# An attention unit's transposes and values one slot later, and two weight blocks loaded in the last group

### What is the reference?

```python
p = x @ lp['w_in']
p_att, p_rw = p[..., :ATT_COLS], p[..., ATT_COLS:]
q, k, v = split_cols(p_att, ATT_SIZES)          # 1024, 128, 128 columns
q = rope(q.reshape(B, T, ATT_HEADS, HEAD_DIM), pos)
k = rope(k.reshape(B, T, ATT_KV_HEADS, HEAD_DIM), pos)
...
s = jnp.einsum('bnqkgd,bnskd->bnkgqs', qc, kb, preferred_element_type=jnp.float32) * ATT_SCALE
s = jnp.where(valid[None, :, None, None, None, :], s, -jnp.inf)
p = sink_softmax(s, sinks.astype(jnp.float32).reshape(ATT_KV_HEADS, ATT_GROUP, 1))
o = jnp.einsum('bnkgqs,bnskd->bnqkgd', p.astype(v.dtype), vb)

def sink_softmax(s, sink):
    m = jnp.maximum(jnp.max(s, -1), sink)
    p = jnp.exp(s - m[..., None])
    den = jnp.sum(p, -1) + jnp.exp(sink - m)
    return p / den[..., None]
```

### Which lines change?

In the list of slots the transposes of a unit move from one to two slots behind its scores, and the values from two to three; the list is one slot longer. The blocks of `wab` are placed one further round (block 4 in place 0, block b in place b+1), and blocks 4 and 0 are loaded at the start of unit 5 of the last group's eight; blocks 1 and 2, and then 3, are loaded where four blocks, and then block 4, were loaded before. What is computed stays the same.

```diff
--- before.py
+++ after.py
@@ -323,7 +323,7 @@
     place = {}
     for x in AUNITS:
         place[x] = max(len(place), start.get(x[0], -7) + 7)
-    end = max(place.values()) + 3
+    end = max(place.values()) + 4
     for i in range(end):
         for x, p in place.items():
             if i == p:
@@ -337,10 +337,10 @@
             if s0 <= i < s0 + 4:
                 put(i, ("q", t, i - s0))
         for x, p in place.items():
-            if i == p + 1:
+            if i == p + 2:
                 put(i, ("tr", x))
         for x, p in place.items():
-            if i == p + 2:
+            if i == p + 3:
                 put(i, ("pv", x))
         for t, s0 in start.items():
             if i == s0 + 2:
@@ -998,7 +998,7 @@
             pb, free = att_ring(t).take(("kv", t))
             for w in s.need("pe", ("wab", 4), *ready, *free): pe.wait_ge(*w)
             for kc in range(16):
-                r_ = mm(pb[:rows, 0:256], src(kc), wab[:, 4, kc, :], kc == 0, kc == 15)
+                r_ = mm(pb[:rows, 0:256], src(kc), wab[:, 0, kc, :], kc == 0, kc == 15)
             r_.then_inc(*s.inc("pe_done", ("kv", t)))
 
         def att_q(t, i):
@@ -1010,7 +1010,7 @@
                 for w in s.need("pe", ("wab", 2 * j), ("wab", 2 * j + 1), *free): pe.wait_ge(*w)
             pb = att_ring(t).at(("q", t, j))
             for kc in range(8 * (i % 2), 8 * (i % 2) + 8):
-                r_ = mm(pb[:rows, :].rearrange("p (b n) -> p b n", b=2), src(kc), wab[:, 2 * j:2 * j + 2, kc, :], kc == 0, kc == 15)
+                r_ = mm(pb[:rows, :].rearrange("p (b n) -> p b n", b=2), src(kc), wab[:, 2 * j + 1:2 * j + 3, kc, :], kc == 0, kc == 15)
             if i % 2 == 1:
                 r_.then_inc(*s.inc("pe_done", ("q", t, j)))
 
@@ -2146,7 +2146,7 @@
 
             for w in s.need("pool", *before): pool.wait_ge(*w)
             for blk in blks:
-                pool.dma_start(out=wab[:, blk], in_=w_att[blk]).then_inc(*s.inc("wab_ld%d" % blk, ("wab", blk), by=16))
+                pool.dma_start(out=wab[:, (blk + 1) % 5], in_=w_att[blk]).then_inc(*s.inc("wab_ld%d" % blk, ("wab", blk), by=16))
 
         for q in range(2):
             load_rw(q)
@@ -2233,14 +2233,16 @@
             for th, gi, u, k in now:
                 if th == "P":
                     prep(gi, u, k)
+                    if (gi, u, k) == (3, 5, 0):
+                        load_att((4, 0), ("hp", 3, 15), ("xnb", 3, 3))
                 elif th == "R":
                     recur(gi, u[0], u[1], k)
                 elif th == "X" and k == 2:
                     load_rw(RW_AT[(gi, "lor%d" % u, -1)] + NWB)
                 elif th == "Q" and (gi, u, k) == (3, 0, 0):
-                    load_att((0, 1, 2, 3), ("hp", 3, 15), ("xnb", 3, 3), ("bon", 3, 7), ("x", 3, "lor2", -1), ("lor", 3, 2, "act"), ("XVb", 3, 7))
+                    load_att((1, 2), ("bon", 3, 7), ("x", 3, "lor2", -1), ("lor", 3, 2, "act"), ("XVb", 3, 7))
                 elif th == "Q" and (gi, u, k) == (3, 1, 0):
-                    load_att((4,), ("tr", 2, 3, 7), ("tr", 1, 3, 7))
+                    load_att((3,), ("tr", 2, 3, 7), ("tr", 1, 3, 7))
                 elif th == "A" and gi == "kv":
                     att_roped(u, "k")
                 elif th == "A" and gi == "q" and k % 2 == 1:
```

### Where does the old version spend its time?

How to read it: one execution, slowest core, us unless ns; L and a number is a source line. 1 busy time by engine, 2 the same in 40 slices (tenths; PEclk the granted TensorE clock), 3 DMA queues, 4 the chain that set the end, 5 groups by cost and what they waited for, 6 DMA issues and landing times.

```text
span 2640.1 us, 59801 instructions; the slowest of 8 cores (2622.2 to 2640.1 us)
## 1 busy us (share of the span) xinstructions
PE 2165.1 (82%) x23196; PEld 1275.0 (48%) x23196; DVE 1371.2 (52%) x2958; ACT 1090.5 (41%) x2119; POOL 585.6 (22%) x696
## 2 busy tenths in 40 slices
PE   1777777688887888787674797899999999999994
PEld 0344445444443434443332344566666666666662
DVE  2556566555654655543333237766651156666457
ACT  2676567555554655512334215433320023333125
POOL 0334243233341433222222232000001100000100
PEclk9988899798898999897665698999999999999997
DMA  5332343333332322510000143344434554443744
GB/s 121 82 74 48 65 98 74 80 83 81 67 56 40 61 49 50 100 51 11 1 11 16 32 73 69 66 79 73 72 56 72 82 88 73 73 73 55 118 78 143
DMA packets 62134, 177.90 MB, mean 67 GB/s; under 512 B 11968, under 2 KB 20832, under 8 KB 58880
## 3 DMA queue, kind: packets, MB, share of 16 engines
q0 software_dynamic: 41088, 139.15, 31.2%
q1 hardware_dynamic: 20768, 34.93, 4.0%
HBM read 300.40 MB, written 12.79 MB: 119 GB/s over the span
## 4 chain that ended last, share of the span: by engine, by line
PE 66%; DVE 12%; ACT 8%; issue 7%; DMA 3%; POOL 3%; DVEq 0%; ACTq 0%; SPq 0%; POOLq 0%
PE pIP L752 21%; PE pVB L752 10%; PE pPS L752 8%; PE pVA L752 5%; PE pVC L752 5%; PE pR L752 5%; PE pVB L753 3%; PE pVA L753 3%; PE pVC L753 2%; POOL Pn L2257 2%; PE pR L753 2%; DVE WT L1765 1%; ACT WT L1313 1%; DVE mn L1898 1%; DMA wab<-w_att 1%
## 5 line engine op out<-in xcount | busy, mean ns | idle before, releaser
L752 PE MATMUL pIP<-hT,wsl 128*128 128x512 bf16 (+2 forms) x1840 | 401.1, 363 | 21.7 <-DMA wsl<-w_rw 10.8
L752 PEld LDWEIGHTS pIP<-hT,wsl 128*128 128x128 bf16 x1840 | 146.4, 103 | 207.8 <-issue 107.2
L752 PE MATMUL pIP<-h1T,wsl 128*128 128x354 bf16 (+1 forms) x1056 | 167.5, 317 | 20.6 <-ACT h1T L1486 20.6
L1765 DVE TENSOR_TENSOR WT<-pVB,WT 128x512 bf16<-128x512 f32 (+1 forms) x131 | 89.3, 681 | 152.6 <-PE pVB L753 139.5
L2139 POOL DMA_DIRECT2D wsl<-w_up x88 | 46.5, 531 | 550.0 <-PE pIP L752 188.9
L752 PE MATMUL pVB<-h1T,wsl 128*128 128x354 bf16 (+1 forms) x1056 | 165.7, 314 | 2.9 <-DVE acc L2034 2.9
L753 PE MATMUL pVA<-Lk,WT 64*64 64x64 bf16 (+1 forms) x2624 | 75.9, 199 | 80.9 <-ACT WT L1313 78.1
L752 PEld LDWEIGHTS pIP<-h1T,wsl 128*128 128x128 bf16 x1056 | 103.2, 98 | 80.0 <-issue 21.4
L752 PEld LDWEIGHTS pVB<-h1T,wsl 128*128 128x128 bf16 x1056 | 102.6, 97 | 60.8 <-issue 3.2
L753 PEld LDWEIGHTS pVA<-Lk,WT 64*64 64x64 bf16 (+1 forms) x2624 | 58.9, 112 | 140.9 <-issue 140.4
L1310 ACT CAST Lk<-pVA 128x512 bf16<-128x512 f32 (+1 forms) x164 | 94.6, 577 | 55.3 <-PE pVA L753 54.6
(11 more groups left out here) (535 smaller groups left out, 4967.3 us busy)
## 6 DMA issues: line engine op xcount, KB each, us to landing
wsl<-w_rw POOLq DMA_DIRECT2D x98, 512.0 KB, 5.6
wsl<-w_up POOLq DMA_DIRECT2D x88, 512.0 KB, 5.2
wsl<-w_dn POOLq DMA_DIRECT2D x64, 352.0 KB, 5.6
xt<-xseq SPq DMA_DIRECT2D x16, 1024.0 KB, 6.2
wsl<-w_out POOLq DMA_DIRECT2D x16, 512.0 KB, 5.2
wab<-w_att POOLq DMA_DIRECT2D x5, 1024.0 KB, 24.0
h1T<-w_dn POOLq DMA_DIRECT2D x12, 352.0 KB, 18.0
y_main<-RB SPq DMA_DIRECT2D x8, 352.0 KB, 2.2
```

Source lines behind the costliest of these rows:

```text
L752: return pe.matmul(out, lhsT, rhs, start=start, stop=stop)
L1765: dve.tensor_tensor(dst, c3(VB.at(("B", k) + K)[:, :], NCH)[:, :, 64:64 + C], WT[(k - 1) % 2][:, :, 1, 0:C], ALU.add).then_inc(*s.inc("dve ...
```

### What were the times without the change?

| what | before |
|---|---|
| median (lowest to highest) of 3 runs | 2648.17 us (2641.99 to 2677.39) |
| the profiled execution's time, and its span on the slowest core | 2641.69 us, 2640.1 us |
| spans of the 8 cores | 2622.2 to 2640.1 us |
| busy in the span: TensorE, VectorE, ScalarE, GpSimd | 82%, 52%, 41%, 22% |
| mean granted TensorE clock, core 0 | 0.902 |
| TensorE waiting for the normalisation on GpSimd (L2257) | 94.2 us in 31 waits (66.3 and 27.9) |
| TensorE waiting for a block of `wab` | 7.2 us, once |
| first wait of the slots to first output projection | 1228.9 to 1489.4 us |

### What did the forecast say?

The prediction took one chain through the engines, 7.07 us per attention slot, as the bound. Its terms, 69 - 4 + 16 + 4 = 85 us less, gave 2563 us, between 2535 and 2595.

### What happened to the run time?

The kernel now needs 3.5% less time.

The kernel takes 0.9648 of the time before (95% interval 0.9617 to 0.9679), which of 2648.17 us is 2555 us, 93 us less (85 to 101). Of its four timed executions, 2551.14, 2554.08, 2761.40 and 2797.09 us, the last two had cores at a granted clock of 0.80 to 0.83, in the third on both dies and in the fourth on one, and are left out of the ratio. The profiled execution took 2551.14 us, its span is 2549.6 us on core 0 (before: 2640.1 us on core 0).

The account below looks back on a forecast made before the run.

Parts of the forecast that it names:

- The main cause: Attention slots: one chain through TensorE, VectorE and GpSimd bounds each at 7.07 us; moved later, it spans two slots, 3.5 each.
- Slots without a projection: 22 of the 38 attention slots: 21 at full gain save 3.27 us each, 69 us, reaching 3.8 us a slot.
- the added one: The slot added at the end of the attention's list: claimed to cost 4 us.
- Slots with a half projection: The 16 other attention slots: a half query projection already fills the wait, so a gain of 1 us each, 16 us.
- a fuller TensorE may hold a better clock: Attention slots: a clock better than the 0.50 to 0.67 seen would add to the gain; no size given.
- Weights: Before the first key projection: TensorE idles 7.2 us for the last weight block; loading it earlier counted as 4 us.
- The rival: Attention slots: ScalarE empties transposes after the next exponentials, slots stay near 7 us, 2655 us; chance of within 2%: 0.08.

### Why was the prediction right?

It forecast 85 us less, 2563 us; measured are 93 us less, 2555 us. The attention goes through slots: in each TensorE does the scores of one unit (64 queries and one key head), in 16 of them a half of a query projection, and the transposes and the values of earlier units.

The main cause was read rightly. Before, TensorE's transposes of a unit needed in the same slot a normalisation whose reciprocal stood, on VectorE, behind the maximum of the next unit, and so behind TensorE's own next scores. Each slot was one closed loop through three engines, 7.07 us long, in which TensorE worked 3.2 us. One slot of distance more lets the loop close once in two slots: 3.53 us a slot. The later transposes and values alone, with the weights loaded as before, took 83 us off, nine tenths of the 93, and TensorE's wait for the normalisation went from 94.2 us to none. What shows that it was the order, and not a latency a unit must have, is the kernel before with just the reciprocal put ahead of the maximum: slots of 4.36 us and 65 us less, with no slot moved. What shows that slack at another place does nothing is the values alone one slot later: the wait stays at 96.3 us and the kernel takes 11 us more.

The Trainium skill, page "PSUM — Partial Sum Buffer", section "Engine vs sequencer instructions", says that the queues of ScalarE, VectorE and GpSimd are strictly first in, first out, and that matmuls start and complete in program order. The trace agrees for VectorE: with the two short instructions of the reciprocal ahead of the maximum, and nothing else changed, the kernel took 65 us less.

Term by term:

- Slots without a projection: forecast to go from 7.07 to 3.8 us, a gain of 3.27 each. The 14 of them after the last projection, with the added one, were to give 14 times 3.27 less 4, 42 us; from the last projection on the trace shows 41.0. Counted from maximum to maximum the first 11 of them went from 78.1 to 40.8 us, 3.39 each; the last ones, which hold fewer parts of a unit, gave 1.8 us with the added slot and not 5.8.
- Slots with a half projection: forecast to gain 1 us each, 16 us. Counted from maximum to maximum the 16 went from 117.3 to 90.9 us, a gain of 26.5, while the 8 others ahead of the last projection gave 22.3, where 23 were forecast. This is the term that was too small, and the reason stood in the prediction without a number: a fuller TensorE may hold a better clock. In this part of the slots it ran at a mean clock of 0.77 where it had 0.64, and its busy time fell by 20.2 us; the projections' own matmuls took 50.1 us and not 58.2.
- Weights: TensorE's wait of 7.2 us was counted at 4, for the recurrence that goes on beside it. With the weights loaded and placed as after, and the slots as before, the kernel took 6 us less (3 to 9), and from the issue of the later loads to the first slot the trace shows 7.5 us less. The recurrence hid almost nothing.

That the sum came as near as 8 us is in part luck. It counted waiting alone, 39 us in the part with projections and 42 behind it; of waiting 26.6 and 41.8 us went, 13 us less than the sum had, and 19.4 us of busy time, which it had at nothing, came on top. The better clock goes with the shorter slots and not with the weights: in the part with projections it was 0.64 before, 0.67 with the weights alone and 0.68 with the values alone later, where the slots stayed long, and 0.80 with transposes and values later and the weights as before, 0.78 with the reciprocal ahead of the maximum. That the fuller engine is what brought it was not tested by itself.

The three measured terms also add up: 87.8 us in the slots and 7.5 in front of them, less 4.9 us by which the profiled core of the kernel after reached this stretch later than that of before (its issue of the later weight loads is at 1094.84 us, not 1089.91, with nothing changed ahead of the early loads that could do it), is 90.4 us; the spans differ by 90.5.

The rival was that ScalarE, which copied the transposes out of PSUM only after the next exponentials, would keep the slots near 7 us and make it 2655 us. Its mechanism is real and its size was wrong: in the kernel after TensorE does wait 21.0 us for those copies, and with the copies put ahead of the exponentials the kernel takes 16 us less. But this loop too spans two slots after the change, so it is 3.5 us a slot and not 7.

### What carries over to other kernels?

When every engine in a stage is half idle, measure the distance between two like instructions and walk the chain back through each engine's program order; where it closes within one step, the step costs the whole chain. Then either put the producing instruction ahead of the one that waits on the next item, which is one line and gave 65 us by itself here, or move the consumer a step later, which gave 83; the two together were not run. After that look for the next loop through another engine's order: here putting ScalarE's copies ahead of its exponentials was worth 16 us more, and mostly in the part where slots with projections stand (12.1 us there, 2.8 behind it), so judge a loop in each kind of step by itself.

### What did the runs show of the hardware?

A busy TensorE is not always a fast one. In the kernel after, busy time by windows (window, its us, then TensorE, its weight loads, VectorE, ScalarE, GpSimd, then granted clock, DMA share and GB/s):

```profile
1000.00:1020.00 20.00, 17.89 (x404) 11.05 (x409) 12.70 (x30) 11.79 (x24) 8.31 (x8) 1.00 0.35 60
1360.00:1380.00 20.00, 17.28 (x91) 9.08 (x92) 13.11 (x36) 14.67 (x65) 9.01 (x7) 0.50 0.17 27
```

Nearly the same busy time, at 2.4 GHz in the first window and at 1.2 GHz in the second, where all work is short groups of transposes, values and scores with waits of up to about 1 us between them. Behind the last projection the clock hardly moved with the change (0.52 and 0.56), so the gain there is all idle time; the better clock (0.64 to 0.77) came in the part where slots with projections stand. The Trainium skill, page "TensorE: Matmul & The Clock Gate", section "Part 1: The HAM clock gate", has the half-rate clock as the default state, released by activity. The trace agrees in that the clock rose in the first part of the slots as they grew denser; in the second window above it stayed at the low level.
